# The final layer normalization of five token tiles: moments of two tiles moved to ScalarE, tiles handled in another order

### What is the reference?

```python
def layer_norm(x, g=None, b=None):
    xf = x.astype(jnp.float32)
    mu = jnp.mean(xf, -1, keepdims=True)
    var = jnp.mean(jnp.square(xf - mu), -1, keepdims=True)
    y = (xf - mu) * lax.rsqrt(var + LN_EPS)
    if g is not None:
        y = y * g.astype(jnp.float32) + b.astype(jnp.float32)
    return y.astype(x.dtype)
...
    x = layer_norm(ALPHA * x + g2 * expert_choice_ffn(u, w_router, w_e_gate, w_e_up, w_e_down), ln2_g, ln2_b)
    return x, s_f, s_b
```

### What was edited?

The tiles are loaded in the order 0, 3, 1, 2, 4. ScalarE makes the moments of tiles 3 and 4 itself: a Copy over the tile that collects its sum, a small one that turns the sum to -mean, a Square with that as bias that collects the sum of squares, and the root. VectorE keeps `bn_stats` for tiles 0 to 2 and does the finishing passes in another order: moments of 0, 1, 2, both passes of tile 3, then the three products, then both passes of tile 4. Tile 3's store stands behind the scaling of tile 2 in ScalarE's order; the GpSimd adding stores of tiles 0 to 2 wait for the products as before.

```diff
-            for t in range(NT):
+            for t in (0, 3, 1, 2, 4):
...
-            for t in range(NT):
-                act.wait_ge(sem("moments2"), t + 1 + min(t, NSPREAD))
+            def own_moments(t):
+
+                n = 3 * (t - NSPREAD)
+                unused = slot(1)[:, 0:D]
+                act.wait_ge(sem(f"y_back{t}"), 16)
+                A(unused, h[:, t, :], ACT.Copy, accum_out=mv[:, t, 0:1]).then_inc(sem("tile_sum"), 1)
+                act.wait_ge(sem("tile_sum"), n + 1)
+                A(mv[:, t, 0:1], mv[:, t, 0:1], ACT.Copy, scale=-1.0 / D).then_inc(sem("tile_sum"), 1)
+                act.wait_ge(sem("tile_sum"), n + 2)
+                A(unused, h[:, t, :], ACT.Square, bias=mv[:, t, 0:1], accum_out=mv[:, t, 1:2]).then_inc(sem("tile_sum"), 1)
+                act.wait_ge(sem("tile_sum"), n + 3)
+                A(rstd[:, t:t + 1], mv[:, t, 1:2], ACT.Sqrt, bias=eps_ln, scale=1.0 / D).then_inc(sem("root2"), 1)
...
+            root(0)
+            own_moments(3)
+            scale_tile(0)
+            root(1)
+            root(2)
+            scale_tile(1)
+            scale_tile(2)
+            store_tile(3)
+            own_moments(4)
+            store_tile(4)
...
             for t in range(NSPREAD):
-                pool.wait_ge(sem("y"), t + 1)
+                pool.wait_ge(sem("y"), TILE_DONE[t])
                 pool.dma_start(O[1][P * t:P * t + P, :], h[:, t, :], accum_op=ALU.add).then_inc(sem("y_start"), 16)
...
+            def own_products(t):
+                dve.wait_ge(sem("tile_sum"), 3 * (t - NSPREAD) + 2)
+                centred = slot(1)[:, D * (t - 2):D * (t - 1)]
+                s.add(V.scalar_tensor_tensor(centred, h[:, t, :], mv[:, t, 0:1], ln2row[:, 0, :], ALU.add, ALU.mult))
+                dve.wait_ge(sem("root2"), ROOT[t])
+                rs.add(V.reciprocal(rstd[:, t:t + 1], rstd[:, t:t + 1]))
+                rs.settle()
+                s.settle()
+                V.scalar_tensor_tensor(h[:, t, :], centred, rstd[:, t:t + 1], ln2row[:, 1, :], ALU.mult, ALU.add).then_inc(sem("y"), 1)
...
+            tile_moments(0)
+            tile_shift(0)
+            tile_moments(1)
+            tile_moments(2)
+            own_products(3)
+            tile_shift(1)
+            tile_shift(2)
+            tile_product(0)
+            tile_product(1)
+            tile_product(2)
+            own_products(4)
...
+AGGREGATED, SHIFT_READY = (1, 3, 4), (2, 5, 6)
+ROOT, SCALED, TILE_DONE = (1, 4, 5, 2, 8), (3, 6, 7), (2, 3, 4, 1, 5)
```

More of the change, by code:

```diff
@@ L1419, in _, with root, scale_tile, store_tile @@
             inner_sample(E - 1)
-            for t in range(NT):
-                act.wait_ge(sem("moments2"), t + 1 + min(t, NSPREAD))
-                A(rstd[:, t:t + 1], mv[:, t, 1:2], ACT.Sqrt, bias=eps_ln).then_inc(sem("root2"), 1)
[L1424 to L1429, removed]
+            def own_moments(t):
[9 more added lines that the diff above has]
+                A(rstd[:, t:t + 1], mv[:, t, 1:2], ACT.Sqrt, bias=eps_ln, scale=1.0 / D).then_inc(sem("root2"), 1)
+            def root(t):
+                act.wait_ge(sem("moments2"), AGGREGATED[t])
+                A(rstd[:, t:t + 1], mv[:, t, 1:2], ACT.Sqrt, bias=eps_ln).then_inc(sem("root2"), 1)
+            def scale_tile(t):
+                act.wait_ge(sem("moments2"), SHIFT_READY[t])
+                A(h[:, t, :], h[:, t, :], ACT.Identity, bias=bn[:, t, 0:1], scale=rstd[:, t:t + 1]).then_inc(sem("root2"), 1)
+            def store_tile(t):
+                act.wait_ge(sem("y"), TILE_DONE[t])
+                act.dma_start(O[1][P * t:P * t + P, :] if t < ST else O[0], h[:, t, :]).then_inc(sem("out_done"), 16)
+            root(0)
[8 more added lines that the diff above has]
+            store_tile(4)
             act.wait_ge(sem("y_start"), 16 * (NT + NSPREAD))
@@ L2212, in _, with tile_moments @@
             dve.wait_ge(sem("loaded"), 128)
-            for t in range(NT):
+            def tile_moments(t):
                 dve.wait_ge(sem(f"y_back{t}"), 16)
@@ L2218, in _ @@
                 m2.add(V.bn_aggr(mv[:, t, :], bn[:, t, :]))
[L2219 to L2225, removed]
+                assert m2.n == AGGREGATED[t]
@@ L2226, in _, with tile_shift @@
+            def tile_shift(t):
+                dve.wait_ge(sem("root2"), ROOT[t])
                 rs.add(V.reciprocal(rstd[:, t:t + 1], rstd[:, t:t + 1]))
                 rs.settle()
[L2228 to L2232, removed]
+                m2.add(V.scalar_tensor_tensor(bn[:, t, 0:1], mv[:, t, 0:1], -1.0, rstd[:, t:t + 1], ALU.mult, ALU.mult))
+                assert m2.n == SHIFT_READY[t]
@@ new lines, in tile_product @@
+            def tile_product(t):
+                dve.wait_ge(sem("root2"), SCALED[t])
+                V.tensor_tensor(h[:, t, :], h[:, t, :], ln2row[:, 0, :], ALU.mult).then_inc(sem("y"), 1)
+            def own_products(t):
+                dve.wait_ge(sem("tile_sum"), 3 * (t - NSPREAD) + 2)
+                centred = slot(1)[:, D * (t - 2):D * (t - 1)]
+                s.add(V.scalar_tensor_tensor(centred, h[:, t, :], mv[:, t, 0:1], ln2row[:, 0, :], ALU.add, ALU.mult))
+                dve.wait_ge(sem("root2"), ROOT[t])
+                rs.add(V.reciprocal(rstd[:, t:t + 1], rstd[:, t:t + 1]))
+                rs.settle()
+                s.settle()
+                V.scalar_tensor_tensor(h[:, t, :], centred, rstd[:, t:t + 1], ln2row[:, 1, :], ALU.mult, ALU.add).then_inc(sem("y"), 1)
```

### What did one profiled run look like?

How to read it: one execution, slowest core, us unless ns; L and a number is a source line. 1 busy time by engine, 2 the same in 40 slices (tenths; PEclk the granted TensorE clock), 3 DMA queues, 4 the chain that set the end, 5 groups by cost and what they waited for, 6 DMA issues and landing times.

```text
span 1404.6 us, 23653 instructions
## 1 busy us (share of the span) xinstructions
PE 1325.7 (94%) x10464; PEld 731.5 (52%) x10464; DVE 586.7 (42%) x1282; ACT 228.6 (16%) x464; POOL 135.6 (10%) x113
## 2 busy tenths in 40 slices
PE   6999999999999999999999968999999999999992
PEld 2455554657888865666754433443443444433430
DVE  6223236636677644543324773222423222222205
ACT  4311212234422322100100030000000000000001
POOL 0000000000000000000000010212222222223132
PEclk9999999999999999999999987999999999999996
DMA  9831214112000003210154089999999999999976
GB/s 386 374 120 51 99 56 154 60 61 77 2 2 3 3 17 156 114 60 0 60 180 165 30 311 347 401 398 402 400 400 395 402 391 403 403 400 402 418 299 163
DMA packets 32288, 300.74 MB, mean 214 GB/s; under 512 B 4251, under 2 KB 7451, under 8 KB 15676
## 3 DMA queue, kind: packets, MB, share of 16 engines
q1 hardware_dynamic: 21308, 272.51, 48.2%
q0 software_dynamic: 7760, 17.31, 5.0%
q10 hardware_dynamic: 3120, 9.44, 1.7%
HBM read 282.98 MB, written 17.83 MB: 214 GB/s over the span
## 4 chain that ended last, share of the span: by engine, by line
PE 56%; DMA 6%; DVE 3%; issue 0%; ACT 0%; SPq 0%; DVEq 0%
PE bank L685 54%; DMA ring<-w_e_down_dram 3%; DMA front<-w_e_down_dram 2%; PE bank L1112 1%; DVE stats L2216 0%; DMA y_dram<-front,misc 0%; DMA front<-u_dram,misc 0%; DVE misc L2082 0%; DVE hbuf L2222 0%; DVE misc L2080 0%; DMA hbuf<-y_dram 0%; DVE front L2083 0%; PE bank L1114 0%; DVE hbuf L2232 0%; DVE hbuf L2224 0%
## 5 line engine op out<-in xcount | busy, mean ns | idle before, releaser
L685 PE MATMUL bank<-front,ring 128*128 128x128 f32 (+3 forms) x1416 | 401.8, 442 | 2.8 <-ACT misc L1149 1.0
L685 PE MATMUL bank<-ring,front 128*32 128x256 f32 (+3 forms) x2640 | 351.3, 459 | 4.4 <-DVE front L2136 2.3
L685 PEld LDWEIGHTS bank<-front,ring 128*128 128x128 f32 (+1 forms) x1416 | 223.6, 189 | 181.7 <-issue 161.4
L685 PE MATMUL bank<-front 128*32 128x256 f32 (+4 forms) x3080 | 286.5, 357 | 7.2 <-DVE front L1809 4.8
L685 PEld LDWEIGHTS bank<-ring,front 128*32 128x32 f32 (+3 forms) x2640 | 152.2, 126 | 197.2 <-issue 161.7
L685 PEld LDWEIGHTS bank<-front 128*32 128x32 f32 (+3 forms) x3080 | 165.8, 136 | 116.3 <-issue 80.1
L685 PE MATMUL bank<-hbuf,front 128*32 128x256 f32 (+3 forms) x728 | 107.4, 433 | 0.4 <-DVE hbuf L1616 0.4
L1464 POOL DMA_INDIRECT y_dram<-front,misc x64 | 82.7, 1292 | 150.1 <-DVE front L2185 135.5
L2148 DVE STREAM_TRANSPOSE front<-front 32x256 f32<-32x256 f32 x180 | 78.1, 434 | 14.5 <-DMA front<-u_dram,misc 9.3
L1438 POOL DMA_DIRECT2D u_dram<-front x5 | 2.9, 572 | 819.4 <-DVE front L2017 819.4
L685 PEld LDWEIGHTS bank<-hbuf,front 128*32 128x32 f32 (+2 forms) x728 | 55.8, 138 | 48.3 <-issue 32.0
(11 more groups left out here) (306 smaller groups left out, 949.8 us busy)
## 6 DMA issues: line engine op xcount, KB each, us to landing
ring<-w_e_down_dram SPq DMA_DIRECT2D x18, 2048.0 KB, 26.2
ring<-w_e_gate_dram SPq DMA_DIRECT2D x16, 2048.0 KB, 25.9
ring<-w_e_up_dram SPq DMA_DIRECT2D x16, 2048.0 KB, 23.9
front<-w_e_gate_dram SPq DMA_DIRECT2D x12, 2048.0 KB, 26.1
front<-w_e_up_dram SPq DMA_DIRECT2D x12, 2048.0 KB, 26.2
ring<-w_in_dram SPq DMA_DIRECT2D x11, 2048.0 KB, 7.6
front<-w_e_down_dram SPq DMA_DIRECT2D x11, 2048.0 KB, 28.8
ring<-w_mod_dram SPq DMA_DIRECT2D x10, 2048.0 KB, 13.7
```

Source lines behind the costliest of these rows:

```text
L685: return pe.matmul(out, lhsT, rhs, start=(k == 0), stop=(k == n - 1))
```

### How fast was the old version?

| | before |
|---|---|
| time, median of 3 (lowest to highest) | 1410.34 us (1408.76 to 1410.35) |
| the profiled execution's own time | 1406.4 us |
| its span in the profile | 1404.6 us |
| end of the last matmul burst to end of span | about 1377 to 1404.6 us |
| VectorE busy, 1382.5 to 1401.0 us | 16.8 of 18.5 us |
| ScalarE busy, 1382.5 to 1401.0 us | 5.2 of 18.5 us |
| mean busy share of the 16 DMA engines, 1388 to 1394 / 1394 to 1401 / 1401 to 1404.6 us | 0.92 / 0.90 / 0.36 |

### What was predicted before the run?

VectorE's end with the last plain store, and the DMA engines, were taken to bound the tail. Bytes from 1394.6 plus 10.2 and 1.5 us gave 1406.2 for 1403.0, +3.1 us on 1410.34: 1413.2 us, range 1408.6 to 1415.4.

### What happened to the run time?

Run time went up by 0.53%.

| | before | after |
|---|---|---|
| median (lowest to highest), runs side by side | 1410.10 us (1407.97 to 1410.35), 6 runs | 1417.97 us (1415.59 to 1421.92), 6 runs |
| ratio after / before | | 1.0053, 95% interval 1.0041 to 1.0064 |
| the profiled execution's own time | 1406.4 us | 1415.85 us |
| its span | 1404.6 us | 1414.0 us |
| first load of `y_dram` issued ("the tail begins") | 1379.01 us | 1381.67 us |

The change made the kernel 7.9 us slower (0.56% by the medians, 0.53% by the ratio). The profiled spans differ by 9.4 us, but 2.7 of that lies ahead of the tail. Six later kernels whose code does not differ ahead of the tail began it between 1380.3 and 1383.3 us, so I leave those 2.7 us out as a difference between executions and measure everything from the beginning of the tail: it grew by 6.8 us.

What follows compares the result with a forecast made beforehand.

Steps and rivals of the forecast that it cites:

- VectorE's last pass ends 1.2 us earlier: End of VectorE's work: with 3.0 us of statistics removed but not all kept, near 1399.2 in place of 1400.4 us.
- Adding stores put at about 2.7 us of the engines for 512 KB: DMA engines in the tail: adding stores run at about 197 GB/s against 400 for plain traffic, about 2.7 us per 512 KB.
- The 10.2 us for three adds and a plain store: DMA engines before the change: three adds and tile 3's store fill them from about 1390 to 1400 us.
- Bytes of the first add: First product after the reorder: ends near 1392.6, its store issued near 1393.2, bytes from about 1394.6 us.
- tile 3's plain store queue with the adds: DMA engines after the change: tile 3's store counted with the three adds in the 10.2 us owed from 1394.6.
- Last landing: End of the DMA work: about 1406.2 in place of 1403.0 us, after 10.2 us plus the last store's 1.5.
- Two bounds given for the tail: Tail: VectorE busy until 1400.4 us with the last plain store 2.6 us after issue; behind it, adding stores loading the DMA engines.
- The rival named: Tail: adding stores overlap each other and plain stores, so VectorE's end decides: minus 1.2 us, 1409.1 us; no separate chance given.

### Why was the prediction wrong?

The measured change was +7.9 us, to 1417.97; forecast was +3.1 us, 1413.2, with 1408.6 to 1415.4 as the range. The direction held, and so did the mechanism up to the DMA engines; the forecast size was less than half of the measured one. Times "into the tail" count from the first load of `y_dram`, the tail runs from there to the end of the span, and the "old time scale" is that of the trace before, whose tail began at 1379.01 us.

The main cause of the measured outcome: the order puts the three products of tiles 0 to 2 behind both passes of tile 3, so that GpSimd's three adding stores are issued late and within 2 us of each other. They keep the 16 DMA engines busy for 3.0 us each, packet times added up, and queue: the last landed 10.4 us after its issue and not 6.1. Its issue came 2.4 us later, together 6.7 us, and GpSimd's closing drain, which ends 4.5 us behind that landing, passes this on to the end in full: the tail grew by 6.8 us. Making only the three adding stores of the old kernel wait for the third product, with no arithmetic touched, took 1417.66 us beside 1410.74; undoing the orders while ScalarE kept its moments took 1409.91 beside 1409.39.

Point by point:

- Forecast that VectorE's last pass ends 1.2 us earlier: right. It ended 20.1 us into the tail instead of 21.4. The accumulating ScalarE passes cost what was assumed: 1.04 and 1.15 us, with 0.19 us each to read the sum out.
- Adding stores put at about 2.7 us of the engines for 512 KB: nearly. Their packets took 9.0 us for three, 3.0 each, against 4.0 us for three plain stores issued the same way. (The 10.2 us for three adds and a plain store was read off the view; 3 x 2.7 + 1.5 is 9.6.)
- Bytes of the first add forecast from 15.6 us into the tail (1394.6 on the old time scale): 1.2 us too early. They began at 16.8, because tile 1, now third in the load order, kept VectorE waiting for 1.7 us. That was made good, by luck, by an error the other way: I let tile 3's plain store queue with the adds, and it had landed (2.6 us after its issue) before they moved a byte.
- Last landing forecast to move from 1403.0 to 1406.2: right within a microsecond. On the old time scale the last add landed at 1406.6 and the prompt's store at 1406.9. (The sums were rounded loosely: 1394.6 + 10.2 + 1.5 is 1406.3, and 1410.34 + 3.1 is 1413.4 and not 1413.2; neither matters here.)
- Two bounds given for the tail, VectorE's end with the last plain store and the DMA engines: here the prediction failed. I took 1403.0 us, the last plain store's landing, as what ends the kernel before, and the 1.6 us from there to the end of the span as a fixed closing. The kernel ended by the last adding store, which landed at 1399.9 us, and by GpSimd's closing DRAIN instruction, which ran until 1404.35; that all stores had landed at 1403.0 did not end it. So the landing that counts moved from 1399.9 to 1406.6, by 6.7 us, and not from 1403.0 to 1406.2. The term mis-sized is the closing behind the last add: 1.6 us assumed, 4.5 measured (4.7 to the end of the span). With it my own sum gives 1406.2 + 4.7 = 1410.9, +6.3 us, or 1416.6 us.
- The rival named, that adds issued close together overlap and cost less than their engine time, did not happen: landings 5.4, 8.1 and 10.4 us after the issue.

That the drain follows GpSimd's own DMAs is shown from three sides. With the three stores plain and issued by SyncE, GpSimd's drain ended 4.5 us behind the landing of its last remaining DMA, 10 us before the end, and the kernel took 1406.71 us beside 1409.39, faster than before the change. With the same plain stores issued by GpSimd it took 1412.85. And 4 KB more, issued by GpSimd behind everything in the old kernel, made it 1416.70 us. (Both kernels with plain stores leave out the addition of `ln2_b` to tiles 0 to 2.)

What stays open: what the drain does for its 4.5 us. In the two kernels whose last GpSimd DMA was plain and landed soonest, the drain ended 5.6 and 7.0 us behind the landing, 9.5 and 9.6 us behind the issue; that this is a second bound, a least time from the last issue, is a reading of two kernels and was not isolated. The timed runs give +7.9 us where the tails of the two profiled executions give +6.8, and +3.5 us for GpSimd's plain stores where the tail gives 0.5. Each tail comes from a single execution, runs of one kernel lie up to 9.3 us apart (1407.01 to 1416.35 us over 25 runs of the kernel before), and the traced execution of the kernel before, 1406.4 us, was faster than every timed run of it; the rest is not accounted for.

### What carries over to other kernels?

Find out which event ends the program before sizing a change at its end: if the views show a stretch in which no engine and no DMA is busy, something they don't count is running, and here it was GpSimd's closing drain, which ended 4.5 us or more behind the landing of its last DMA. Let GpSimd's DMAs be the first to leave in a tail and give the last ones to another engine's queue; adding stores in particular should be issued as each tile is ready, since bunching three of them cost 6.9 us over the same three issued one by one (1417.66 beside 1410.74 us). A saving on the busiest compute engine (1.3 us here) is worth nothing if the order that brings it delays what the drain waits for.

### What did the runs show that I had not expected?

- GpSimd's closing DRAIN ended 4.5 us behind the landing of its last DMA in all six kernels where that was an adding one, also in the one where that landing came 14 us before the end of the kernel, and 9.5 to 9.6 us behind the issue in two whose last DMA was plain and landed within 3.9 us. A DMA of 4 KB that landed 0.3 us behind the last store lengthened the kernel by 7.3 us.
- The views of the profile don't show that time: the chain of waits ends at VectorE's last pass, and the last 4.5 us are empty of work and traffic.
- An adding store's 4 KB packet took 0.37 us on average, a plain one's 0.17 us, issued by the same engine from the same tiles.
